# A hybrid Mamba-2 layer on 8 cores: both mixers' steps in another order on all four engines

## The diff under test

Each engine's one loop for both mixers becomes two, one for each super-block, with another order of the steps and other offsets between the stages. Steps that did several items in a row (the transposes, the four weights `W`, the two squares, the silus of x and z, the two halves of y, the state updates, the sample steps) become single items that the loops place one by one. `y_state` loses its second half to `own_state`. Some waits are added where an item now may come before the last reader of its buffer. No arithmetic changes, nor do buffers and ring sizes. The core of the diff follows; left out are the same kind of splitting in the other helpers, and the new loops of the first super-block but for that of TensorE.

```diff
--- before.py
+++ after.py
@@ -480,7 +480,7 @@
-    def turn(un):
+    def turn_x(un):
         u, nch = un.u, un.nch
...
+
+    def turn_b(un):
+        u, nch = un.u, un.nch
+        xc = k.xc[un.i % 2]
         p = k.take(pe, ('B_tm', u), k.narrow)
...
+
+    def turn_cb(un):
+        u, nch = un.u, un.nch
+        xc = k.xc[un.i % 2]
...
@@ -539,19 +547,18 @@
-    def states(un):
+    def states(un, c0):
         u = un.u
         pe.wait_ge(act_done, ('B_tm', u))
         pe.wait_ge(dve_done, ('xw', u))
-        for c0 in (0, 2):
-            p = k.take(pe, ('dS', u, c0), k.narrow)
-            for c in (c0, c0 + 1):
-                i = mm(p[:, (c - c0) * 256:(c - c0 + 1) * 256], k.B_tm[:, c, :], k.xw[:, c, :])
-            i.then_inc(mm_done.up(('dS', u, c0)), 1)
+        p = k.take(pe, ('dS', u, c0), k.narrow)
+        for c in (c0, c0 + 1):
+            i = mm(p[:, (c - c0) * 256:(c - c0 + 1) * 256], k.B_tm[:, c, :], k.xw[:, c, :])
+        i.then_inc(mm_done.up(('dS', u, c0)), 1)
 
     def y_sum(un):
         u = un.u
-        xc = k.xc[un.i % 2]
+        pe.wait_ge(act_done, ('x_tm', u))
         for pr in range(2):
             p = k.take(pe, ('y', u, pr), k.narrow)
...
@@ -561,16 +568,16 @@
-    def y_before(un):
+    def y_before(un, pr):
         u = un.u
         xc = k.xc[un.i % 2]
-        for pr in range(2):
-            p = k.take(pe, ('yo', u, pr), k.narrow)
-            pe.wait_ge(act_done, ('ST16', u))
-            for c in range(4):
-                cs = slice(c * 128, (c + 1) * 128)
-                i = mm(p[:, cs], k.ST16[:, c, pr * 128:(pr + 1) * 128], xc[:, 3, cs])
-            i.then_inc(mm_done.up(('yo', u, pr)), 1)
+        p = k.take(pe, ('yo', u, pr), k.narrow)
+        pe.wait_ge(act_done, ('ST16', u))
+        pe.wait_ge(act_done, ('xc', u, 3))
+        for c in range(4):
+            cs = slice(c * 128, (c + 1) * 128)
+            i = mm(p[:, cs], k.ST16[:, c, pr * 128:(pr + 1) * 128], xc[:, 3, cs])
+        i.then_inc(mm_done.up(('yo', u, pr)), 1)
 
...
                 i = mm(p[:, 256 + pr * 128 + t:256 + pr * 128 + t + 8], k.S16[q % 2][:, b, pr * 128:(pr + 1) * 128], k.xcs[un.g % 2][:, 3, t:t + 8])
         i.then_inc(mm_done.up(('yo', un.g, q), ('y', u)), 1)
+
+    def own_state(un, q):
+        u = un.u
...
@@ -627,76 +637,151 @@
-        for i in range(len(units) + 2 + sb.s):
-            un, u1, u2, s0, s1, s2, s3 = around(units, i)
-            if i == 2 and sb.s:
-                dt_turn(sb, sb.parts[2])
...
+        if sb.first:
+            for i in range(-1, len(units) + 2):
+                nx, un, u1, u2, u3 = near(units, i)
+                if un:
+                    proj(un, (1,))
+                if i == 1:
+                    dt_turn(sb, sb.parts[1])
+                if u1:
+                    states(u1, 0)
+                if u2:
+                    group_norm(u2, k.narrow)
+                if un:
+                    proj(un, (4,))
+                if i == -1:
+                    dt_turn(sb, sb.parts[0])
+                if un:
+                    proj(un, (5,))
+                if i == 0:
+                    decay(un, (0, 1, 2, 3))
+                if un and un.i:
+                    decay(un, (1,))
+                if u1:
+                    states(u1, 2)
+                    y_sum(u1)
+                if i == 16 and sb.first:
+                    pool_v(sb, 3, k.dense)
+                if un:
+                    conv(un)
+                if u1:
+                    y_before(u1, 0)
+                    y_before(u1, 1)
+                if nx:
+                    proj(nx, (0,))
+                if un and un.i:
+                    decay(un, (3,))
+                if un:
+                    turn_x(un)
+                    turn_b(un)
+                if un and un.i:
+                    decay(un, (2,))
+                if nx:
+                    proj(nx, (3,))
+                if i == -1:
+                    dt_sum(sb, sb.parts[1])
+                if nx:
+                    proj(nx, (2,))
+                if un:
+                    turn_cb(un)
+                if i == 16 and sb.first:
+                    pool_v(sb, 2, k.dense)
+                if nx and nx.i:
+                    decay(nx, (0,))
+        else:
+            for i in range(0, len(units) + 4):
+                nx, un, u1, u2, u3 = near(units, i)
+                sx, s0, s1, s2, s3, s4 = [x.smp if x else None for x in near(units, i) + near(units, i - 4)[1:2]]
+                if i == 0:
+                    dt_turn(sb, sb.parts[0])
+                if s3:
+                    own_state(s3, 3)
+                if u1:
+                    conv(u1)
+                if s2:
+                    y_state(s2, 1)
+                if u2:
+                    y_before(u2, 0)
+                if i == 2 and sb.s:
+                    dt_turn(sb, sb.parts[2])
+                if s3:
+                    y_state(s3, 2)
+                if s2:
+                    y_sum_s(s2)
+                if i == 1:
+                    dt_sum(sb, sb.parts[1])
+                if s3:
+                    y_state(s3, 3)
+                if s1:
+                    conv_s(s1)
+                if u2:
+                    y_sum(u2)
+                if un:
+                    proj(un, (0,))
+                if u2:
+                    y_before(u2, 1)
+                if u1 and sb.s:
+                    decay_pair(u1, (0, 1))
+                if u1:
+                    turn_x(u1)
+                if s1:
+                    decay_s(s1)
+                if un:
+                    proj(un, (1,))
+                if i == 1 and sb.s:
+                    dt_sum(sb, sb.parts[2])
+                if u1:
+                    turn_cb(u1)
+                if un:
+                    proj(un, (2,))
+                if s1:
+                    turn_s(s1)
+                if i == 1:
+                    dt_turn(sb, sb.parts[1])
+                if s0:
+                    proj(s0, (0, 1))
+                if u1:
+                    turn_b(u1)
+                if un:
+                    proj(un, (3,))
+                if u1:
+                    states(u1, 0)
+                if i == 18:
+                    pool_v(sb, 3, k.narrow, (1,))
+                if s2:
+                    own_state(s2, 2)
+                if un and un.i:
+                    decay(un, (0,))
+                if s3:
+                    group_norm(s3, k.narrow if i < 18 else (7,))
+                if u1:
+                    states(u1, 2)
+                if i == 17 and sb.s:
+                    pool_v(sb, 3, k.dense, (0,))
+                if s0:
+                    proj(s0, (2, 3))
+                if s1:
+                    own_state(s1, 0)
+                    y_state(s1, 0)
+                if u2:
+                    group_norm(u2, k.narrow)
+                if un:
+                    proj(un, (4,))
+                if un and un.i:
+                    decay(un, (1,))
+                if un:
+                    proj(un, (5,))
+                if un and un.i:
+                    decay(un, (2,))
+                if s0:
+                    proj(s0, (4, 5))
+                if i == 0:
+                    decay(un, (0, 1, 2, 3))
+                if s1:
+                    own_state(s1, 1)
+                if un and un.i:
+                    decay(un, (3,))
...
@@ -903,12 +988,19 @@
-    def to_tokens(un):
-        u, nch = un.u, un.nch
+    def tokens_x(un):
+        u = un.u
         act.wait_ge(mm_done, ('x_tm', u))
+        if un.i:
+            act.wait_ge(mm_done, ('y', un.sb.units[un.i - 1].u, 1))
         e.copy(k.x_tm[:, :, :, :], k.of(('x_tm', u))[:, :].bitcast(BF16)[:, 0:1024].rearrange("p (c e d) -> p c e d", c=8, e=2)).then_inc(
             act_done.up(('x_tm', u)), 1)
+
+    def tokens_b(un):
+        u = un.u
         act.wait_ge(mm_done, ('B_tm', u))
+        if un.i:
+            act.wait_ge(mm_done, ('dS', un.sb.units[un.i - 1].u, 2))
         e.copy(k.B_tm[:, :, :], k.of(('B_tm', u))[:, :].bitcast(BF16)[:, 0:512].rearrange("p (c d) -> p c d", c=4)).then_inc(
             act_done.up(('B_tm', u), ('out', ('B_tm', u))), 1)
 
...
@@ -935,7 +1029,7 @@
-    def decay_w(un):
+    def decay_w(un, r=0):
         u, n = un.u, un.n
...
-        for r in range(4):
-            act.wait_ge(dve_done, ('arg', u, r))
-            if un.i:
-                act.wait_ge(mm_done, ('y', un.sb.units[un.i - 1].u, 1))
-            e.activation(k.W[:, r, 0:n], k.lbm[:, r, 0:n], AF.Exp).then_inc(act_done.up(('dec', u, r)), 1)
+        act.wait_ge(dve_done, ('arg', u, r))
+        if un.i:
+            act.wait_ge(mm_done, ('y', un.sb.units[un.i - 1].u, 1))
+        e.activation(k.W[:, r, 0:n], k.lbm[:, r, 0:n], AF.Exp).then_inc(act_done.up(('dec', u, r)), 1)
...
@@ -1056,68 +1146,138 @@
-        for i in range(len(units) + 2 + sb.s):
-            un, u1, u2, s0, s1, s2, s3 = around(units, i)
-            if i == 2 and sb.s:
...
```

(300 more changed lines are left out.)

355 lines of the change are left out of this document (155 added, 200 removed).

## The program it belongs to

```python
xbc = jax.nn.silu(conv)                       # 4-tap causal convolution of proj
cb = einsum('bcqgn,bcsgn->bcqsg', Cm, Bm)     # chunks of 128 tokens
w_in = cb[..., None] * decay * dt[:, :, None]
y_diag = einsum('bcqsgr,bcsgrp->bcqgrp', w_in, x)
xw = (decay_s * dt)[..., None] * x
st = einsum('bcsgn,bcsgrp->bcgrpn', Bm, xw)
h_last, h_prev = lax.scan(lambda h, i: (i[0] * h + i[1], h), h0, (chunk_decay, st))
y_off = einsum('bcqgn,cbgrpn->bcqgrp', Cm, h_prev) * exp(a_cs)[..., None]
y = (y_diag + y_off + d_skip * x) * silu(z)
y = rmsnorm of y in each of the 8 groups
```

## The kernel as it stood

| | before |
|---|---|
| median of 3 runs | 2357.83 us (2356.18 to 2578.79) |
| profiled execution, its own time | 2357.53 us |
| span of the profiled core | 2355.9 us (cores: 2344.0 to 2355.9) |
| PE (TensorE matmul) busy | 2164.9 us, 92% |
| DVE (VectorE) busy | 1071.4 us, 45% |
| ACT (ScalarE) busy | 947.3 us, 40% |
| POOL (GpSimd) busy | 602.8 us, 26% |
| chain that ended last | PE 75%, DVE 11%, issue 6%, ACT 5% |

### Profiler output for the unedited kernel

One profiled execution on the slowest core, in us unless ns is written; L12 is line 12 of the kernel. 1 busy time (PEld: TensorE's weight loads), 2 busy tenths in 40 slices (PEclk: granted clock), 3 DMA queues, 4 the chain that ended last, 5 costly groups with the idle time before them and its releaser, 6 DMA issues.

```text
span 2355.9 us, 41548 instructions; the slowest of 8 cores (2344.0 to 2355.9 us)
## 1 busy us (share of the span) xinstructions
PE 2164.9 (92%) x15058; PEld 1078.4 (46%) x15058; DVE 1071.4 (45%) x2060; ACT 947.3 (40%) x1699; POOL 602.8 (26%) x637
## 2 busy tenths in 40 slices
PE   6999889998999999989999878887878999999996
PEld 2444444444444444434554444444444555455543
DVE  2111478888523311263221476777778323422134
ACT  3110479896211211262110467776773311311124
POOL 2000135454100000031000246766672100000003
PEclk9999899999999999999999989999989999999998
DMA  9745535347774437279445416766668674333422
GB/s 156 104 57 75 121 47 87 68 82 105 97 143 74 75 54 108 45 170 197 63 68 76 126 34 151 160 149 152 145 148 166 98 141 74 60 61 51 73 45 81
DMA packets 217879, 234.93 MB, mean 100 GB/s; under 512 B 18224, under 2 KB 179984, under 8 KB 217552
## 3 DMA queue, kind: packets, MB, share of 16 engines
q0 software_dynamic: 174112, 139.78, 42.3%
q1 hardware_dynamic: 43568, 92.48, 12.5%
HBM read 331.73 MB, written 40.28 MB: 158 GB/s over the span
## 4 chain that ended last, share of the span: by engine, by line
PE 75%; DVE 11%; issue 6%; ACT 5%; POOL 1%; DMA 1%; SPq 1%; DVEq 0%; ACTq 0%; POOLq 0%
PE bank L368 74%; DVE sb_arena L1422 2%; DVE sb_arena L1398 2%; DVE sb_xn L1230 1%; ACT sb_arena L1026 1%; DVE sb_arena L1351 1%; DMA sb_arena<-xT 1%; DVE sb_arena L1433 1%; DVE sb_arena L1230 1%; ACT sb_arena L822 1%; DVE sb_S L1422 1%; ACT sb_arena L909 1%; PE bank L491 1%; ACT sb_arena L904 1%; SPq L1945 1%
## 5 line engine op out<-in xcount | busy, mean ns | idle before, releaser
L368 PE MATMUL bank<-sb_xn,sb_wsl 128*128 128x512 bf16 (+1 forms) x5232 | 1023.0, 351 | 31.5 <-DVE sb_arena L1433 17.7
L368 PEld LDWEIGHTS bank<-sb_xn,sb_wsl 128*128 128x128 bf16 x5232 | 472.4, 99 | 538.8 <-issue 68.9
L368 PE MATMUL bank<-sb_arena 128*128 128x512 bf16 (+5 forms) x2888 | 407.4, 290 | 73.5 <-DVE sb_arena L1433 13.2
L368 PE MATMUL bank<-sb_arena,sb_wsl 128*128 128x512 bf16 (+1 forms) x2096 | 405.9, 349 | 1.1 <-DVE sb_arena L1616 0.9
L1240 DVE TENSOR_TENSOR sb_arena<-bank,sb_arena 128x512 bf16<-128x512 f32 (+1 forms) x220 | 134.3, 612 | 480.5 <-PE bank L368 479.9
L843 ACT ACTIVATE sb_arena<-bank 128x512 f32<-128x512 f32 (+1 forms) x220 | 116.8, 533 | 506.6 <-PE bank L368 475.4
L368 PEld LDWEIGHTS bank<-sb_arena 128*128 128x128 bf16 (+2 forms) x2888 | 205.5, 102 | 250.5 <-issue 107.3
L368 PEld LDWEIGHTS bank<-sb_arena,sb_wsl 128*128 128x128 bf16 x2096 | 190.5, 99 | 200.5 <-issue 3.6
L368 PE MATMUL bank<-sb_xn,sb_arena 128*128 128x512 bf16 (+1 forms) x1168 | 226.2, 350 | 1.9 <-DVE sb_xn L1230 1.8
L822 ACT ACTIVATE sb_arena<-sb_arena 128x512 bf16<-128x512 f32 (+1 forms) x200 | 100.2, 556 | 290.7 <-DVE sb_arena L1252 222.2
L1252 DVE SCALAR_TENSOR_TENSOR sb_arena<-bank,sb_arena 128x512 f32<-128x512 f32 (+1 forms) x80 | 48.9, 611 | 244.7 <-PE bank L368 244.7
(11 more groups left out here) (158 smaller groups left out, 1949.0 us busy)
## 6 DMA issues: line engine op xcount, KB each, us to landing
sb_wsl<-w_gu POOLq DMA_DIRECT2D x25, 1024.0 KB, 15.9
sb_wsl<-w_in POOLq DMA_DIRECT2D x20, 1024.0 KB, 13.7
sb_wsl<-w_in POOLq DMA_DIRECT2D x32, 512.0 KB, 15.4
sb_arena<-ssm SPq DMA_DIRECT2D x32, 512.0 KB, 5.2
o_ssm_s<-sb_arena SPq DMA_DIRECT2D x32, 512.0 KB, 4.2
sb_arena<-w_gu POOLq DMA_DIRECT2D x13, 1024.0 KB, 13.9
sb_wsl<-w_d POOLq DMA_DIRECT2D x9, 1024.0 KB, 12.5
hscr<-sb_arena SPq DMA_DIRECT2D x4, 2048.0 KB, 8.1
```

Source lines behind the costliest of these rows:

```text
L368: return e.matmul(out, l, r, start=start, stop=stop)
```

## Expected

The prediction took TensorE, with gaps made by the order, to set the time in both mixers. It summed 40 + 3 + 3 - 6 = 40 us gained, so 2318 us, range 2272 to 2362 us.

## On the chip

Slower: a run takes 1.2% more time than it did.

The changed kernel takes 2389.13 us (median of 5 runs; before 2359.65 us beside it). The ratio is 1.0124, with a 95% interval of 1.0106 to 1.0142: slower, by about 29 us or 1.2%, clear of the noise and within 2%. Executions in which the cores of one die ran at a lower clock are left out of all ratios; of the experiment on the late loads only one execution is left, so it has no interval.

What follows compares the result with a forecast made beforehand.

Steps and rivals of the forecast that it cites:

- TensorE sets the time in both mixers, with gaps of 87 of 420 us in the second: Both mixers: TensorE busy 143.67 of 150 us in the first, 333.31 of 420 us in the second, leaving 87 us idle.
- No engine is full there: Second mixer: VectorE 302, ScalarE 293 and GpSimd 279 of 420 us busy, so the order makes TensorE's gaps.
- About 40 of the 87 idle us go: Second mixer: the new order of gating, projections and sample states removes about half of TensorE's idle time, 40 us.
- The first mixer gives 3 us: First mixer: at most 6.3 us in 150 can go; with ScalarE and VectorE nearly full, 3 us gained in all.
- Closing gaps gives back some clock, 3 us: Long stretch: granted clock 0.94 against 0.98 in its middle; closing gaps may give some 3 us.
- The deeper stages cost 6 us to fill and drain: Deeper stages fill and drain for one more turn, which costs back about 6 us.
- The other side: Second mixer: one item ahead of its reader's turn stalls TensorE 3 us in 16 units, 2406 us; over 2% slower, 0.11.

Runs made afterwards that it cites:

- the experiment on the late loads: The changed kernel with two merge slabs and the pooling weights at the first mixer's end loaded in turn 16, not turns 19 and 20: 2388.11 us.

## Looking back

### Why the prediction was wrong

The main cause of the measured outcome, stated first: the new order runs VectorE's operations with two SBUF operands beside long unbroken runs of GpSimd work, and many of them wait until GpSimd pauses. In the second mixer those operations took 131.7 us in place of 59.4 us. Keeping one operand of the 32 group normalizations in PSUM, with the same order, took 44.7 us off the kernel (2385.11 to 2340.41 us) and made it faster than before the change (ratio 0.9919). With the additions to y reading PSUM too, GpSimd's run of instructions closed up, the 16 normalizations of the sample, still with two SBUF operands, took 65.0 us in place of 12.1, and the kernel was back at 2389.6 us. Without that cause the change would have been a gain, as the gain in the steady parts then covers the second loss, that at the heads and tails of the mixers (44 us by the trace). The kernel came out 71 us above the forecast: some 45 us of that are the missing gain of the second mixer and of the clock, 38 us are heads and tails beyond the 6 us that were counted, and the first mixer's steady part gave 12 us more than forecast.

- *TensorE sets the time in both mixers, with gaps of 87 of 420 us in the second.* Right as a reading. After the change 75 us are idle in the same stretch, and its matmuls run at a granted clock of 0.91 and not 0.94.
- *No engine is full there, since VectorE has 302 of 420 us, so the gaps come from the order.* This is the step that failed. I took busy time as a property of the instructions. It was 302 us because GpSimd stood waiting for the last addition to y, which it needs for the gating, while VectorE ran its work with two SBUF operands; the old order kept the two apart. With that wait shortened (85.5 us before, 50.0 after) the two met, and 365 of 420 us were busy for fewer instructions. With the old order put back in the second super-block the wait was 79.6 us again and the mean normalization at 0.88 us, where the new order has 2.14.
- *About 40 of the 87 idle us go.* They did not: in the 15 steady units, between the first and the last convolution, TensorE's idle time fell from 81.1 to 71.0 us, and its slower matmuls took that back, so the units took 404.8 us where they took 403.0. The gain that the order can give is there once the conflict is mended: with the scale of the normalization in PSUM 42.4 us were idle, 38.7 fewer than before, and the units took 357.5 us.
- *The first mixer gives 3 us.* Too low for its steady part, which gave 15.0 us although ScalarE and VectorE were busy some 90% of it; a head of +10.1 and a tail of +14.1 us turned it into a loss. With the new order in the first super-block alone the kernel took 2373.0 us, 12.6 us more than before.
- *Closing gaps gives back some clock, 3 us.* With the change as it is it went the other way: the granted clock of the whole profiled core fell from 0.974 to 0.958, and TensorE's busy time rose by 8.6 us for the same matmuls. With the scale in PSUM, where the gaps did close, the clock of the steady units was 0.97 (0.95 before) and the matmuls took 6.8 us less. Why the clock fell with 10 us less idle is not shown.
- *The deeper stages cost 6 us to fill and drain.* Mis-sized: heads and tails cost 10.1 + 14.1 + 13.6 + 6.0 = 43.8 us. What depth alone costs was not measured. The transposes of dt were put ahead of the projections that used to cover its chain (waits of 12.7 and 16.3 us), and three weight loads were sent late (14.4 us); these three waits sum to 43.4 us. I had the moved lines of the diff before me and did not price them. With all the loads sent early the first tail fell from 54.4 to 40.7 us, but the slowest core was no faster. With the transposes moved back behind four or five projections, and one of the loads early, the heads took 67.5 us in sum and not 69.2, and the kernel gained nothing: new waits of 9.9, 4.3 and 7.4 us took the place of the old. What would mend the heads was not found.
- *The other side was a bank ring that stalls TensorE by 3 us in each unit.* TensorE did stall on bank readers, 26.5 us behind VectorE's addition of the skip term to y (9.4 before), but because VectorE came late and not because the ring was taken in a bad order: TensorE takes the banks in the same order in the kernel in which VectorE runs the second normalization sooner, and there that wait is 4.1 us; with the scale in PSUM as well, which holds a bank longer, it is 3.1 us.

The Trainium skill, SBUF — State Buffer, section "Who interferes with whom", says that a VectorE instruction with two SBUF inputs contends with a GpSimd instruction that reads SBUF, and that one with at most one SBUF input, outside the modes that use two ports, does not. The traces agree with both halves: 2.1 us against 0.74 us for the same normalization. The same page of the Trainium skill, section "SBUF: two separate sides", says that whichever starts first gets the shared pair of ports for the whole instruction and that the other blocks. Taken for one instruction at a time, that would end the wait with the GpSimd instruction that is running; here the one that waited was held for several in a row, 4.57 us for four and 12.83 us for twelve, and the measurement decides.

### What to carry to other kernels

Before reordering, mark which VectorE operations have two SBUF operands and what GpSimd does beside them: a wait of GpSimd may be what keeps them apart, and removing it can cost more than the wait. A busy share is no spare room until the mean length of the groups has been compared between orders, and one operand kept in PSUM takes an operation out of the conflict, though the next one may inherit it. One-time steps that move in the same diff, late loads and a chain that loses its cover, are priced one by one.

### What the runs showed of the hardware

A VectorE operation with both operands in SBUF mostly does not slip in between two GpSimd instructions that follow each other directly. It was seen waiting for four (4.57 us for a 512-column operation that takes 0.74 us with one operand in PSUM) and for twelve (12.83 us for a 128-column one that takes 0.34 us undisturbed). It was done 0.56 us after the last of the four and 0.15 us after the last of the twelve. GpSimd's own instructions kept their length beside the first (1.05, 1.93, 1.03 us). It is not always so: after the change an addition to y, held from 1592.12 us, was done at 1594.10, 0.56 us after a GpSimd instruction had ended, and there it was the next GpSimd instruction that took longer, 1.48 us where the same one takes 1.03 us. So the price of a conflict follows the length of GpSimd's run without a gap far more than the size of the VectorE operation. With one operand in PSUM the 32 normalizations lay between 731 and 749 ns, beside the same GpSimd work.
